# Subtracting each chunk's own decays inside VectorE's minimum and ScalarE's exponential instead of on GpSimd

## What was changed

GpSimd's subtraction over both directions is gone. Once for all heads GpSimd computes `da_own`, the own sum of direction 1 less that of direction 0, and `na_own`, minus that of direction 0. For each of the four heads of a pair VectorE does one scalar_tensor_tensor (direction 1's sums less `da_own`, then the minimum with direction 0's), straight from the loaded data, and ScalarE adds `na_own` as the bias of its exponential: min(s0, s1 - (a1 - a0)) - a0 = min(s0 - a0, s1 - a1). VectorE now waits for the load itself, and semaphore counts are four for each pair.

```diff
--- before.py
+++ after.py
@@ -208,6 +208,8 @@
     rtok = const("rtok", [P, NT])
     soft = const("soft", [P, 2, 6, QR])
     dist = const("dist", [P, 3 * CHUNK])
+    da_own = const("da_own", [P, H])
+    na_own = const("na_own", [P, H])
     side = at("side_sb", [1, len(MAYBE)], room(4 * len(MAYBE)), I32)
 
     r1 = room(38 * K)
@@ -438,13 +440,6 @@
                 gp.tensor_tensor(dist[:, c:c + CHUNK], dist[:, c:c + CHUNK], edge, ALU.add).then_inc(S("dist_done"), 1)
 
 
-            def decay_args(q):
-
-                dt_before(q)
-                pool.wait_ge(S("seg_landed"), 32 * (q + 1))
-                gp.tensor_tensor(seg[:], seg[:], acum_own[:, :, 4 * q:4 * q + 4].unsqueeze(3).to_broadcast((P, 2, 4, CHUNK)),
-                                 ALU.subtract).then_inc(S("seg_done"), 1)
-
             def dt_before(q):
 
                 if q == 0:
@@ -459,7 +454,7 @@
 
             def decay_masks(q):
 
-                pool.wait_ge(S("arg_done"), q + 1)
+                pool.wait_ge(S("arg_done"), 4 * (q + 1))
                 gp.tensor_tensor(seg[:, 1], tri[:, 1, :].unsqueeze(1).to_broadcast((P, 4, CHUNK)), dt_row(1, q), ALU.mult
                                  ).then_inc(S("mask_step"), 1)
                 pool.wait_ge(S("mask_step"), 4 * q + 2)
@@ -469,7 +464,7 @@
                 gp.tensor_tensor(seg[:, 1], seg[:, 1], cb[:].unsqueeze(1).to_broadcast((P, 4, CHUNK)), ALU.mult
                                  ).then_inc(S("mask_step"), 1)
                 pool.wait_ge(S("mask_step"), 4 * q + 4)
-                pool.wait_ge(S("decay_done"), q + 1)
+                pool.wait_ge(S("decay_done"), 4 * (q + 1))
                 gp.tensor_tensor(seg[:, 0], seg[:, 0], seg[:, 1], ALU.mult).then_inc(S("w_done"), 1)
                 pool.wait_ge(S("x_own_done"), 2 * q + 2)
                 if q >= 1:
@@ -524,16 +519,13 @@
 
             dt_between()
             dt_weights()
-
-            for i in range(STEPS):
-                q = pair_prep(i)
-                if q is not None:
-                    decay_args(q)
-                if i == STEPS - 1:
-                    decay_args(PAIRS - 1)
-                if q is not None:
-                    decay_masks(q)
-            decay_masks(PAIRS - 1)
+            pool.wait_ge(S("sums_moved"), 3)
+            gp.tensor_tensor(da_own[:], acum_own[:, 1, :], acum_own[:, 0, :], ALU.subtract).then_inc(S("own_args"), 1)
+            gp.tensor_scalar(na_own[:], acum_own[:, 0, :], -1.0, None, ALU.mult).then_inc(S("own_args"), 1)
+
+            for q in range(PAIRS):
+                dt_before(q)
+                decay_masks(q)
 
 
         @block.scalar
@@ -609,8 +601,11 @@
                 sc.copy(h_sb[:].rearrange("p d e -> p (d e)"), ps[:, 5, :]).then_inc(S("h_moved"), 1)
 
             def decay_exp(q):
-                act.wait_ge(S("arg_done"), q + 1)
-                sc.activation(seg[:, 0], seg[:, 0], ACT.Exp).then_inc(S("decay_done"), 1)
+                act.wait_ge(S("own_args"), 2)
+                for r in range(4):
+                    act.wait_ge(S("arg_done"), 4 * q + r + 1)
+                    sc.activation(seg[:, 0, r, :], seg[:, 0, r, :], ACT.Exp, bias=na_own[:, 4 * q + r:4 * q + r + 1]
+                                  ).then_inc(S("decay_done"), 1)
 
             def c_silu():
                 act.wait_ge(S("c_conv"), G * TAPS)
@@ -1054,8 +1049,11 @@
 
             def decay_min(q):
 
-                dve.wait_ge(S("seg_done"), q + 1)
-                ve.tensor_tensor(seg[:, 0], seg[:, 0], seg[:, 1], ALU.min).then_inc(S("arg_done"), 1)
+                dve.wait_ge(S("own_args"), 2)
+                dve.wait_ge(S("seg_landed"), 32 * (q + 1))
+                for r in range(4):
+                    ve.scalar_tensor_tensor(seg[:, 0, r, :], seg[:, 1, r, :], da_own[:, 4 * q + r:4 * q + r + 1], seg[:, 0, r, :],
+                                            ALU.subtract, ALU.min).then_inc(S("arg_done"), 1)
 
             def y_pair(q):
 
```

## What the kernel has to compute

```python
a_cum = jnp.cumsum(a, axis=2)
a_cum_t = jnp.moveaxis(a_cum, 2, -1)
seg = a_cum_t[..., :, None] - a_cum_t[..., None, :]
lower = jnp.tril(jnp.ones((Q, Q), dtype=bool))
decay_in = jnp.exp(jnp.where(lower, seg, -jnp.inf))
CB = jnp.einsum('bclgn,bcsgn->bcgls', Cc, Bc)
y_diag = jnp.einsum('bcgls,bcgrls,bcsgrp->bclgrp', CB, decay_in, xdt)
...
y_f = ssd_scan(xs, dt_f, A_f, Bm, Cm)
y_b = flip(ssd_scan(flip(xs), flip(dt_b), A_b, flip(Bm), flip(Cm)))
return y_f + y_b
```

## Where the time went without the edit

| what | value |
| --- | --- |
| time, median of 3 (lowest to highest) | 600.38 us (599.03 to 600.7) |
| profiled execution, time and span of its slowest core | 600.04 us, 598.5 us |
| spans of cores 0 to 7 | 598.5, 598.5, 597.5, 594.8, 596.5, 589.8, 595.8, 590.0 us |
| busy on the slowest core: PE, VectorE, ScalarE, GpSimd | 568.1, 467.0, 342.6, 100.4 us |
| TensorE busy in 200:320 us | 120.00 of 120.00 us |
| GpSimd's subtraction (L445), 128x1024 | x8, 1.897 to 2.857 us, median 1.918 |
| VectorE's minimum (L1058), 128x512 | x8, median 0.686 us |
| ScalarE's exponential (L613), 128x512 | x8, median 0.632 us, each with a table load of 1.283 us |
| one tap of the convolution (L958), 128x1024 | x80, 1.283 to 2.741 us, median 1.285 |
| VectorE's copy of 128x128 (L1052) | 0.28 us |
| granted clock in 437:452 us, core 1 and core 3 | 0.82 and 1.00 |
| longest wait of TensorE for the silu, core 1 and core 3 | 4.6 and 3.5 us |

### Its profile

The page is one execution under the profiler, slowest core; times in us unless marked ns, Lnnn a source line. Parts: engine busy times, 40 slices in busy tenths (PEclk is TensorE's granted clock), DMA queues, the critical chain, the costliest instruction groups (busy, mean ns, idle before and its releaser), DMA issues.

```text
span 598.5 us, 8620 instructions; the slowest of 8 cores (589.8 to 598.5 us)
## 1 busy us (share of the span) xinstructions
PE 568.1 (95%) x2776; PEld 465.1 (78%) x2776; DVE 467.0 (78%) x601; ACT 342.6 (57%) x408; POOL 100.4 (17%) x105
## 2 busy tenths in 40 slices
PE   5989999999999999999999999999879999999995
PEld 2588887888787888888888788887767676888884
DVE  2989999779857676657678777778788997899883
ACT  3656264664736463542735654677569557787771
POOL 2000001762611121410501501050140000000000
PEclk9799999999999999999999999999979999999999
DMA  8963024734122012140336648545699999999960
GB/s 220 315 199 106 2 69 145 112 135 57 50 29 51 28 38 69 36 71 36 102 104 182 201 130 197 173 124 196 192 309 315 339 329 302 316 341 344 343 243 35
DMA packets 22157, 98.56 MB, mean 165 GB/s; under 512 B 2466, under 2 KB 2786, under 8 KB 16354
## 3 DMA queue, kind: packets, MB, share of 16 engines
q1 hardware_dynamic: 19730, 93.79, 49.2%
q10 hardware_dynamic: 2384, 4.23, 6.1%
HBM read 97.45 MB, written 0.56 MB: 164 GB/s over the span
## 4 chain that ended last, share of the span: by engine, by line
PE 71%; DVE 15%; issue 6%; DMA 3%; ACT 3%; DVEq 0%; SPq 0%; ACTq 0%
PE ps L1319 10%; PE ps L1321 10%; PE ps L1320 10%; PE ps L1327 9%; PE ps L1328 9%; PE ps L1330 9%; DVE cacc L958 4%; PE ps L1429 3%; DMA wraw<-wp 2%; DVE llo L1191 2%; PE ps L1576 2%; PE ps L1443 2%; DVE xr L917 1%; DVE wlo L939 1%; PE ps L1445 1%
## 5 line engine op out<-in xcount | busy, mean ns | idle before, releaser
L1319 PE MATMUL ps<-h_all,whi 128*128 128x512 f32 (+1 forms) x336 | 133.4, 397 | 0.9 <-DVE craw L968 0.7
L1321 PE MATMUL ps<-h_all,wlo 128*128 128x512 f32 (+1 forms) x336 | 130.2, 388 | 0.0
L1320 PE MATMUL ps<-h_all,whi 128*128 128x512 f32 (+1 forms) x336 | 129.9, 387 | 0.0
L958 DVE SCALAR_TENSOR_TENSOR cacc<-praw,cols_sb,cacc 128x1024 f32<-128x1024 f32 x80 | 110.5, 1381 | 9.7 <-ACT cacc L590 1.5
L1191 DVE TENSOR_TENSOR llo<-lraw,lhi 128x2048 fp32r<-128x2048 f32 x45 | 100.9, 2287 | 9.1 <-ACT lhi L788 8.9
L939 DVE TENSOR_TENSOR wlo<-wraw,whi 128x1024 fp32r<-128x1024 f32 x76 | 98.0, 1328 | 12.4 <-ACT whi L548 12.2
L548 ACT CAST whi<-wraw 128x1024 fp32r<-128x1024 f32 x76 | 77.8, 1048 | 25.9 <-DMA wraw<-wp 25.9
L788 ACT CAST lhi<-lraw 128x2048 fp32r<-128x2048 f32 x45 | 84.0, 1908 | 6.1 <-PE ps L1330 3.4
L1319 PEld LDWEIGHTS ps<-h_all,whi 128*128 128x128 f32 x336 | 63.1, 188 | 15.1 <-issue 3.3
L1321 PEld LDWEIGHTS ps<-h_all,wlo 128*128 128x128 f32 x336 | 63.1, 188 | 12.9
L1320 PEld LDWEIGHTS ps<-h_all,whi 128*128 128x128 f32 x336 | 63.2, 188 | 11.9
(11 more groups left out here) (234 smaller groups left out, 961.4 us busy)
## 6 DMA issues: line engine op xcount, KB each, us to landing
lraw<-wp SPq DMA_DIRECT2D x45, 1024.0 KB, 12.1
wraw<-wp SPq DMA_DIRECT2D x76, 512.0 KB, 5.8
seg<-cum_d ACTq DMA_DIRECT2D x16, 256.0 KB, 7.8
xr<-xt SPq DMA_DIRECT2D x4, 640.0 KB, 15.0
xr<-xt SPq DMA_DIRECT2D x4, 384.0 KB, 6.6
post<-post SPq DMA_DIRECT2D x2, 512.0 KB, 8.8
x_res<-x_own SPq DMA_DIRECT2D x1, 512.0 KB, 12.2
out<-result SPq DMA_DIRECT2D x2, 256.0 KB, 2.4
```

The source lines that it names most:

```text
L958: ins = ve.scalar_tensor_tensor(dst[:], src[:, :, j:j + CHUNK], w(j), dst[:], ALU.mult, ALU.add)
L1319: te.matmul(dst, wh[:, w], cols_(h_hi, k), start=k == 0, stop=False, skip_group_check=True)
L1320: te.matmul(dst, wh[:, w], cols_(h_lo, k), start=False, stop=False, skip_group_check=True)
L1321: ins = te.matmul(dst, wl[:, w], cols_(h_hi, k), start=False, stop=k == KT - 1, skip_group_check=True)
```

## Timing with the edit

About level: a run takes 0.44% less time than it did.

The kernel after took 597.85 us (median), the kernel before 600.79 us in the same comparison; the ratio is 0.9956, with a 95% interval of 0.9939 to 0.9974, so about 2.6 us faster. Every median here counts all executions, some of which ran in a slower state with one die at a lower granted clock; the ratios leave those out on both sides, each against the kernel before as run in the same comparison, and only they are to be compared. The profiled execution of the kernel after spanned 596.1 us on its slowest core, core 5; its eight cores took 593.8, 591.9, 591.5, 595.8, 590.7, 596.1, 591.7 and 593.5 us. L1055 is now the minimum, L607 the exponential, L953 the tap, L948 the halo copies (four small operations, of at most 14 columns, on the edges of a tile), L934 the weight split, L587 the silu and L1427 the transposes behind it.

A forecast was written before the change was run, and what follows sets the result against it. TensorE was taken to bound 200 to 320 us, so gain could come only where VectorE's convolution feeds it through the silu; -2.0 - 1.6 - 1.3 + 0.9 = -4.0 us gave 596.4 us, between 592.8 and 600.3.

The forecast's parts named there:

- The early stage: Two short TensorE waits for the silu, behind held-up taps and halo copies: all 2.0 us taken back.
- The weight split before the last convolution: Near the end, split 2.81 us beside the subtraction, 1.2 alone, leading to the 4.60 us wait: 1.6 us back.
- The clock: After the 4.60 us wait core 1 loses 2.7 us at clock 0.82; a shorter wait may keep it: half, 1.3 us.
- The added work: Finer VectorE and ScalarE operations: hidden behind TensorE in mid-kernel; last pair delays first late weight splits, 0.9 us at most.
- The feared other side: Late stage: gain lost in waits for weights' transfers, finer work costs 0.9 us plus some early: 602.0 us; slower 0.08.

## Afterwards

### Why the prediction was right, and where its terms were off

**The main cause.** GpSimd's subtraction held up VectorE, and VectorE, through the silu, held up TensorE. With it gone the kernel takes 0.9956 of its time. With only the subtraction left out of the kernel before, the ratio is 0.9943; with GpSimd given about as much other work at the same moments in the kernel after, it is 1.001, of which an estimated 0.0016 is another wait that this work caused. In 148 to 155 us the four taps of the convolution take 5.45 instead of 6.90 us, and TensorE's two short waits for the silu, 2.0 us together, no longer occur. The shorter way from a load to the finished decays is not the cause: in the kernel before neither VectorE nor TensorE ever waited for the subtraction or for what GpSimd made of it.

**What being held up looks like.** Core 1 of the kernel before, the subtraction and what VectorE did beside it, in the timeline and, for the single taps, in the chain of waits (start us, us, what):

```profile
121.80 1.90 POOL L445 TENSOR_TENSOR seg<-seg,acum_own 128x1024 f32<-128x1024 f32 x1
121.82 0.68 DVE L1046 TENSOR_TENSOR xw<-ps,wsel 128x512 f32<-128x512 f32 x1
...
150.95 1.30 DVE cacc L958
...
152.34 2.75 DVE cacc L958
```

The subtraction that began at 151.22 us, within a tap, took 2.77 us itself (1.90 alone), and the next tap 2.75 us (1.29 alone). Within 0.2 us these are the lengths that come out if the subtraction waited for the end of the running tap and the next tap for the end of the subtraction. But the product read from PSUM (the memory of matmul results), started while the first subtraction ran, took its usual 0.68 us. The Trainium skill, page "SBUF — State Buffer", section "SBUF: two separate sides", has the rule: VectorE and GpSimd share one pair of ports to SBUF (the engines' main memory) as an exclusive lock for the length of an instruction, and a VectorE instruction with two SBUF inputs needs it against a GpSimd instruction that reads SBUF. The trace agrees with it: taps, halo copies (the small operations on a tile's edges) and weight splits have two SBUF inputs, the undisturbed product only one.

**Term by term**, on the slowest cores of the two profiled executions (before core 1, after core 5):

- The early stage, 2.0 us back: right. From the second to the sixth tile 66.25 us became 64.23. On all eight cores of the kernel after this stretch is 64.2 us; before it was 63.8 to 66.3, the longer the later a core's loads landed.
- The weight split before the last convolution, 1.6 us back at the long wait: too high. The split went from 2.81 to 1.23 us as foreseen, but from the preceding tile to the transposes 12.14 us became 11.36, 0.78 us. The split itself began 0.28 us later after that tile (2.35 us instead of 2.07), behind its own weight cast. The wait fell from 4.60 to 3.84 us because ScalarE, whose silu stands between, was the next to be late: it had a weight cast that waited 2.00 us for its transfer, then eight copies into `y_hi` (the high parts of the scan's output), and began the silu 0.56 us after the last tap had ended; before, it had sat idle for 1.46 us ahead of this silu. I followed the chain through VectorE and did not ask what ScalarE would be doing at the earlier moment.
- The clock, 1.3 us back if the shorter wait let TensorE keep its full level: none. By the granted clock, core 1 before lost an estimated 0.04 x 17 + 0.18 x 15 = 3.4 us in 420 to 452 us, core 5 after 0.09 x 17 + 0.13 x 15 = 3.5 us. Four cores had been at 1.00 there with waits of 3.0 to 3.5 us; in the kernel after, with 3.3 to 4.5 us, all eight were reduced, 0.89 to 0.91 in 420 to 437 us. The length of the wait alone does not decide it. With the clock held at 1.00 by four dummy matmuls in the long wait in both kernels the gain stays (0.9936 against 0.9991), so it was no source of it that these runs can show.
- The added work, 0.9 us at most at the first late splits and nothing in mid-kernel, where TensorE was never seen to wait: wrong in place. The finer minimum and exponential alone, with the subtraction kept, cost 0.17% (0.05 to 0.3%), 1.0 us, of which 0.5 to 0.6 us is a wait of TensorE for GpSimd that the kernel after doesn't have. But the late stage did not get longer (161.61 to 161.20 us). The price shows in mid-kernel, where I had called it hidden: one tile takes 22.85 us instead of 22.43. It is 22.84 to 22.88 us on all eight cores of the kernel after and 22.84 to 22.90 where the finer work alone was added, but 22.41 to 22.46 before and where the subtraction alone was left out.

Here are GpSimd's last mask product, the weight split beside it and TensorE's first matmul behind it in that tile, first before (core 1), then after (core 5):

```profile
294.90 1.30 POOL L473 TENSOR_TENSOR seg<-seg 128x512 f32<-128x512 f32 x1 [0.20 <-POOL seg L469]
295.77 1.51 DVE L939 TENSOR_TENSOR wlo<-wraw,whi 128x1024 fp32r<-128x1024 f32 x1 [1.87 <-ACT whi L548]
...
297.60 0.40 PE L1319 MATMUL ps<-h_all,whi 128*128 128x512 f32 x1
```

```profile
294.47 1.29 POOL L468 TENSOR_TENSOR seg<-seg 128x512 f32<-128x512 f32 x1 [0.20 <-POOL seg L464]
294.94 1.91 DVE L934 TENSOR_TENSOR wlo<-wraw,whi 128x1024 fp32r<-128x1024 f32 x1 [1.91 <-ACT whi L540]
...
297.10 0.47 PE L1317 MATMUL ps<-h_all,whi 128*128 128x512 f32 x1 [0.20 <-DVE wlo L934]
```

The four small minimums take 1.13 us, not 0.69, so the masks behind them start 0.44 us later and overlap the split by 0.82 us instead of 0.43: 1.91 instead of 1.51 us. TensorE has no slack there and waits: this matmul starts 5.55 us after the read of the tile before it (291.55 us) instead of 5.19 (292.41 us). It is a collision of the same kind as the main one, between another GpSimd instruction and a split, and the change made it longer.

**The sum.** -4.0 us was forecast and -2.6 us measured (0.9956 of 600.79 us). The clock term (1.3 us) and half of the long-wait term (0.8 us) are missing from the gain, and the added work cost 0.4 us on the slowest core instead of 0.9: -2.0 - 0.8 + 0.4 = -2.4 us, the difference of the two spans. The other stretches, +1.1 at the start, -0.8 over five later tiles and -0.4 us behind the long wait, cancel; that the sum closes is in part luck, since cores of one kernel differ by as much there. The feared other side, the gain lost in waits for the late weights' transfers, did not come: the late stage kept what it was given.

### What to carry to other kernels

GpSimd's busy share (17% here) says nothing of what it costs: look for VectorE instructions of one form whose longest is far above their median (1.29 and 2.74 us for a tap of the kernel before), and see which GpSimd instruction ran beside them and whether TensorE waits behind. A GpSimd instruction that is started by a transfer's landing falls on a different moment on every core, and here the slowest core was one on which it fell badly; move such work elsewhere, as here, or start it at a moment of the program's own (not tried here). Before booking a shortened step as gain, ask what every other engine in its chain does at the earlier time.

### What the runs showed of the hardware that I had not expected

- Splitting one operation by head cost more than the columns say: four 128-column VectorE operations (of another kind, with one more operand for each partition) took 1.13 us against 0.69 for one of 512, four 128-column exponentials with a bias 1.28 us against 0.63. Alone, one with a quarter of the columns took 0.346 of 0.686 us and 0.388 of 0.632 us. The Trainium skill, page "VectorE: DVE Perf Modes", section "The TRN2 errata — SBUF-src ops pay a fixed extra latency per instruction", states a fixed extra cost of each VectorE and ScalarE instruction that reads SBUF, whatever its length. The trace agrees: a quarter of the columns took more than a quarter of the time.
- The dummy matmul of float32 ones, 128x512, is recorded as two instructions: seven dummies gave 14 records and 6.17 us, 0.88 us each at full clock, twice what I had taken from the duration of one record.
- Keeping TensorE's clock at 1.00 through the long wait made the kernel before no faster that could be measured (0.9991, 0.9975 to 1.0006), though by the granted clock an estimated 3.4 us were lost on the slowest core of the kernel before.
